# Two of a weight block's four sums made by VectorE, at the head of the block's rests, in a two-layer encoder kernel

### Which function is being tuned?

```python
def squared_relu_mlp(h, w_up, w_down):
    return jnp.square(jax.nn.relu(h @ w_up)) @ w_down
...
x = x + rms_norm(squared_relu_mlp(h, w_up[i], w_down[i]), ffn_post_g[i])
```

### What was edited?

VectorE makes s1 and s2 at the head of `mixed_rest` for a block's first product, after it has waited for both loads of the block and for the last rest of the block two before it. GpSimd waits for these two and makes the other two sums. ScalarE's heads of s1 and s2 wait for a new semaphore; its heads of s4 and of w11 - w21 wait for GpSimd.

```diff
--- before.py
+++ after.py
@@ -132,8 +132,9 @@
 MIXED_UNITS = 2 * (CHUNKS - 1)
 P_A11, P_T2, P_T1, P_T3, P_A21, P_T4, P_A22 = range(PRODUCTS)
 BANK_OF = (0, 1, 2, 3, 0, 3, 2)
-SUMS, FIRSTS, JOINS = 4, 2, 4
-SUM_OF = {P_T2: 2, P_T1: 1, P_T3: 4, P_A22: 3}
+SUMS, PLAIN_SUMS, FIRSTS, JOINS = 2, 2, 2, 4
+SUM_OF = {P_A22: 1, P_T3: 2}
+PLAIN_SUM_OF = {P_T1: 1, P_T2: 2}
 FOLDED = 7
 NEVER = 9
 UPPER, LOWER = slice(0, HALF), slice(HALF, KT)
@@ -347,6 +348,7 @@
         lo_front = sem("lo_front")
         mixed_loaded = [sem(f"mixed_loaded{j}") for j in range(4)]
         mixed_sum = sem("mixed_sum")
+        plain_sum = sem("plain_sum")
         mixed_hi = sem("mixed_hi")
         mixed_lo = sem("mixed_lo")
         product_done = sem("product_done")
@@ -685,10 +687,7 @@
                     s2_sb, s1_sb, s4_sb = [mixed_temp(b, t) for t in range(3)]
                     if b > 1:
                         pool.wait_ge(mixed_lo, of_block(b - 2, PRODUCTS, P_A22 + 1, ii))
-                    nc.gpsimd.tensor_tensor(s1_sb, w21, w22, ALU.add).then_inc(mixed_sum, 1)
-                    pool.wait_ge(mixed_sum, of_block(b, SUMS, 1, ii))
-                    nc.gpsimd.tensor_tensor(s2_sb, s1_sb, w11, ALU.subtract).then_inc(mixed_sum, 1)
-                    pool.wait_ge(mixed_sum, of_block(b, SUMS, 2, ii))
+                    pool.wait_ge(plain_sum, of_block(b, PLAIN_SUMS, PLAIN_SUMS, ii))
                     nc.gpsimd.tensor_tensor(s4_sb, w12, s2_sb, ALU.subtract).then_inc(mixed_sum, 1)
                     nc.gpsimd.tensor_tensor(w21, w11, w21, ALU.subtract).then_inc(mixed_sum, 1)
 
@@ -756,6 +755,8 @@
 
                 if i in SUM_OF:
                     act.wait_ge(mixed_sum, of_block(b, SUMS, SUM_OF[i], ii))
+                elif i in PLAIN_SUM_OF:
+                    act.wait_ge(plain_sum, of_block(b, PLAIN_SUMS, PLAIN_SUM_OF[i], ii))
                 else:
                     act.wait_ge(mixed_loaded[2 * (b % 2) + (i != P_A11)], ii * 32 + 16 * (b // 2 + 1))
                 if after_unit is None:
@@ -1276,8 +1277,24 @@
                 nc.vector.tensor_tensor(w_lo[:, g % 4], raw[:, g % 4], w_hi[:, g % 4].bitcast(f32),
                                         ALU.subtract).then_inc(w_lo_ready, 1)
 
+            def plain_sums(b, ii):
+
+                upper, lower = quarters(2 * (b % 2)), quarters(2 * (b % 2) + 1)
+                s2, s1 = [mixed_temp(b, n) for n in range(2)]
+                if b % (2 * MIXED_UNITS) == 0:
+                    dve.wait_ge(folded_lo, FOLDED * (b // (2 * MIXED_UNITS) + 1))
+                if b > 1:
+                    dve.wait_ge(mixed_lo, of_block(b - 2, PRODUCTS, P_A22 + 1, ii))
+                for j in range(2):
+                    dve.wait_ge(mixed_loaded[2 * (b % 2) + j], ii * 32 + 16 * (b // 2 + 1))
+                nc.vector.tensor_tensor(s1, upper[:, :, P:2 * P], lower[:, :, P:2 * P], ALU.add).then_inc(plain_sum, 1)
+                dve.wait_ge(plain_sum, of_block(b, PLAIN_SUMS, 1, ii))
+                nc.vector.tensor_tensor(s2, s1, upper[:, :, 0:P], ALU.subtract).then_inc(plain_sum, 1)
+
             def mixed_rest(b, i, ii=0):
 
+                if i == P_A11:
+                    plain_sums(b, ii)
                 dve.wait_ge(mixed_hi, of_block(b, PRODUCTS, i + 1, ii))
                 nc.vector.tensor_tensor(slot(w_lo, i), mixed_source(b, i), slot(w_hi, i).bitcast(f32),
                                         ALU.subtract).then_inc(mixed_lo, 1)
```

### Where does the old version spend its time?

How to read it: one execution, slowest core, us unless ns; L and a number is a source line. 1 busy time by engine, 2 the same in 40 slices (tenths; PEclk the granted TensorE clock), 3 DMA queues, 4 the chain that set the end, 5 groups by cost and what they waited for, 6 DMA issues and landing times.

```text
span 1873.4 us, 28170 instructions
## 1 busy us (share of the span) xinstructions
PE 1845.3 (98%) x10762; PEld 1587.8 (85%) x10762; DVE 1158.4 (62%) x1647; ACT 815.8 (44%) x1433; POOL 379.1 (20%) x303
## 2 busy tenths in 40 slices
PE   9999999999999999999999999999999999999997
PEld 7885578889889889898889888897888898989897
DVE  6967966644787557677642366625474368857474
ACT  5216865434546354552123522225553455435361
POOL 0430006400032315104310033300200000522311
PEclk9999999999999999999999999999999999999999
DMA  4330024403233222322231122320351123233331
GB/s 167 124 101 12 1 68 147 146 12 92 78 102 111 93 101 90 124 68 90 90 115 54 46 90 91 102 68 33 137 180 57 60 76 103 79 114 101 100 113 45
DMA packets 99059, 167.73 MB, mean 90 GB/s; under 512 B 5632, under 2 KB 32384, under 8 KB 98688
## 3 DMA queue, kind: packets, MB, share of 16 engines
q1 hardware_dynamic: 98944, 166.15, 27.3%
HBM read 164.03 MB, written 2.10 MB: 89 GB/s over the span
## 4 chain that ended last, share of the span: by engine, by line
PE 62%; DVE 3%; issue 2%; ACT 2%; DVEq 0%; ACTq 0%
PE ps L1976 43%; PE ps L2016 8%; PE ps L2045 4%; PE ps L2138 1%; PE ps L2269 1%; DVE w_lo L1282 1%; PE ps L2278 1%; PE ps L2284 1%; PE ps L2335 1%; PE ps L2343 1%; PE ps L2265 1%; DVE w_lo L1276 0%; PE ps L2071 0%; DVE ff_lo L1290 0%; DVE y_sb L1463 0%
## 5 line engine op out<-in xcount | busy, mean ns | idle before, releaser
L1276 DVE TENSOR_TENSOR w_lo<-raw,w_hi 128x1024 fp32r<-128x1024 f32 x256 | 332.5, 1322 | 235.7 <-ACT w_hi L753 234.1
L753 ACT ACTIVATE w_hi<-raw 128x1024 fp32r<-128x1024 f32 x256 | 264.6, 1058 | 346.4 <-PE ps L1976 334.8
L1976 PE MATMUL ps<-act_hi,w_lo 128*128 128x512 f32 x860 | 341.2, 397 | 2.0 <-DVE act_lo L1427 1.6
L1976 PE MATMUL ps<-act_lo,w_hi 128*128 128x512 f32 x864 | 337.4, 391 | 0.0
L1976 PE MATMUL ps<-act_hi,w_hi 128*128 128x512 f32 x860 | 336.1, 391 | 0.0
L1976 PEld LDWEIGHTS ps<-act_hi,w_lo 128*128 128x128 f32 x860 | 162.3, 189 | 39.1 <-issue 2.5
L1976 PEld LDWEIGHTS ps<-act_lo,w_hi 128*128 128x128 f32 x864 | 163.1, 189 | 34.8 <-issue 1.7
L1976 PEld LDWEIGHTS ps<-act_hi,w_hi 128*128 128x128 f32 x860 | 162.3, 189 | 33.8
L1976 PE MATMUL ps<-ff_lo,w_hi 128*128 128x512 f32 x448 | 174.5, 389 | 0.0
L1976 PE MATMUL ps<-ff_hi,w_hi 128*128 128x512 f32 x448 | 174.5, 389 | 0.0
L1976 PE MATMUL ps<-ff_hi,w_lo 128*128 128x512 f32 x448 | 174.5, 389 | 0.0
(11 more groups left out here) (252 smaller groups left out, 4045.2 us busy)
## 6 DMA issues: line engine op xcount, KB each, us to landing
raw<-in_db_w_qkv SPq DMA_DIRECT2D x72, 512.0 KB, 3.6
raw<-in_w_up SPq DMA_DIRECT2D x64, 512.0 KB, 3.8
raw<-in_w_down SPq DMA_DIRECT2D x64, 512.0 KB, 3.6
raw<-in_xa_wkv SPq DMA_DIRECT2D x32, 512.0 KB, 3.6
raw<-in_da_w_qkv SPq DMA_DIRECT2D x24, 512.0 KB, 3.9
raw<-in_xa_wq SPq DMA_DIRECT2D x16, 512.0 KB, 4.3
raw<-in_xa_wo SPq DMA_DIRECT2D x16, 512.0 KB, 3.7
raw<-in_da_w_o SPq DMA_DIRECT2D x8, 512.0 KB, 3.6
```

Of the source, the lines that this page charges most:

```text
L753: nc.scalar.activation(w_hi[:, g % 4], raw[:, g % 4], ACT.Copy).then_inc(w_hi_ready, 1)
L1276: nc.vector.tensor_tensor(w_lo[:, g % 4], raw[:, g % 4], w_hi[:, g % 4].bitcast(f32), ALU.subtract).then_inc(w_lo_ready, 1)
L1976: last = nc.tensor.matmul(ps[:, s + m, 0:width], left, right, start=(k == 0 and n == 0 and not early), stop=(k == KT - 1 and n == 2))
```

### How long did it take before?

| | |
|---|---|
| time, median of three runs | 1875.35 us (1875.17 to 1875.69) |
| the profiled execution's own time | 1875.17 us |
| its span | 1873.4 us |
| PE busy | 1845.3 us, 98% |
| DVE busy | 1158.4 us, 62% |
| ACT busy | 815.8 us, 44% |
| POOL busy | 379.1 us, 20% |
| chain that ended last | PE 62%, DVE 3%, issue 2%, ACT 2% |

### Faster or slower?

Run time went up by 0.54%.

The kernel became slower: 1884.78 us (median of six runs) against 1874.48 us (median of six runs of the kernel before, taken beside it). The ratio is 1.0054, with a 95% interval of 1.0043 to 1.0065, or 8 to 12 us.

What follows compares the result with a forecast made beforehand. TensorE was taken to bound the kernel, waiting for VectorE's second join in the mixed units. New waits of 9 + 5 us less 10.4 us gave about +3 us, taken as +1.6: 1877 us, range 1867 to 1887.

Steps and rivals of the forecast that it cites:

- What bounds the kernel, and where the change acts: Mixed units: TensorE bounds the kernel; its instruction waits 10.4 us in nine places, all for VectorE's second join.
- The mechanism between the joins: In 18 of 24 blocks two VectorE sums (1.45 us) and a rest meeting GpSimd's sum make the second join 0.5 us late.
- The lag in the third block: Last of the three blocks in each group: ScalarE's later heads add some 0.8 us, six times, 5 us.
- The new waits, 9 + 5 us: TensorE at the second join: 0.5 us late 18 times, 9 us, plus 5 us from ScalarE's later heads, six times.
- The waits that go, 10.4 us: Old collisions of VectorE's rests with GpSimd's sums, worth up to 10.4 us, mostly go as GpSimd's sums are halved.
- The sum, +3 us, shaded to +1.6 us: Whole kernel: 9 + 5 - 10.4, about +3 us, taken as +1.6 since part of ScalarE's lag may be absorbed.
- no measurable change: Whole kernel: time within 0.2% of the kernel before, forecast at 1877 us, chance 0.33.
- slower had been given the largest chance: Whole kernel: slower by over 0.2%, chance 0.38, against 0.29 for faster by over 0.2%.
- The shading: Whole kernel: about +3 us lowered to +1.6 us, since part of the lag from ScalarE's later heads may be absorbed.
- The way to clearly slower: Between the joins: GpSimd precedes the first rest too, both rests take 1.78 us, second join about 1.2 us later, about 1898 us.

### Why the prediction came out as it did

The main cause: VectorE's two sums were put into its queue between the first and the second join of a block (the additions that put its products together), where TensorE has 3.9 us to give, and there one of GpSimd's remaining sums also blocks the second rest (an operand minus its high part, 1.62 us in place of 0.68). The second join, for which TensorE's sixth product waits, then ends 4.41 us after the first began, and TensorE stops in 18 of 24 blocks, for 11.2 us in all, where it stopped 5 times for 5.3 us before. The six groups of four blocks, each counted from its first product to the plain unit behind it, took 7.8 us more. With VectorE's sums cut to one column in 128 TensorE didn't stop at all and the kernel took 1873.2 us; with GpSimd's sums cut so it took 1876.8 us; with GpSimd's full sums merely held back until the second rest was made, 1879.7 us; the kernel before took 1875.05 us beside these, and the change had cost 10.3 us.

- *What bounds the kernel, and where the change acts* (TensorE, and its wait for the second join): right. The wait vanished and the loss with it when VectorE's sums were short.
- *The mechanism between the joins* (two sums of 0.68 us, a first rest that still runs free, a second rest that meets GpSimd's sum): right, item by item. The prediction had the second join end 4.35 us after the first began and each block 0.5 us late; measured were 4.41 us, and waits of 0.33 to 0.50 us in the first two blocks of a group.
- *The lag in the third block* (0.8 us more, through ScalarE's later heads): about right in size: 0.9 to 1.2 us were waited there, 0.55 to 0.9 us more than in a group's first block. That it comes through ScalarE was not shown by itself.
- *The new waits, 9 + 5 us*: measured 11.2 us, a little less.
- *The waits that go, 10.4 us*: this is the term that was mis-sized. The old lag did go: VectorE's first join in a group's third block had come 1.7 to 3.9 us later behind TensorE's product than in the first block, and after the change 0.5 to 0.6 us later. But the line in the profile adds up the multiplications' waits and those of the weight loads at the same stops; the multiplications alone had 5.3 us in five places. It was also taken for granted that a wait saved is as much time saved. With VectorE's sums short, going from 5.3 us of waits to none shortened the six groups by 2.2 us (239.64 to 237.44 us).
- *The sum, +3 us, shaded to +1.6 us*: measured +10.3 us. With 11.2 less 5.3 us the same sum gives +5.9 us; by the lengths of the groups it is +7.8 us. The likeliest time, 1877 us, was 8 us too low, and no measurable change was the wrong forecast; it was the width of the range, 1867 to 1887 us, that held the time, and slower had been given the largest chance. The shading (part of the lag would be absorbed) went the wrong way: the new waits did come out 2.8 us below the 14, but the old ones were 5.1 us less than the 10.4 taken off.
- *The way to clearly slower* (GpSimd gets ahead of the first rest too, about 1898 us): did not occur. The first rest took 0.68 us and GpSimd's sum stretched to 1.61 us.

The 7.8 us of the groups lie just below the interval of the loss (8 to 12 us). The rest, about 2.5 us of the median, stays open: outside the groups the profiled executions differ by dips of the granted clock, 3.0 us in favour of the change before 100 us and 1.6 us against it near 940 us, and one profile of each kernel doesn't show how often these fall in the other executions.

### What carries over to other kernels?

Work moved to an engine with a low busy share (62% here) can still cost time, if it lands in that engine's queue ahead of an operation the bounding engine waits for: count the stretch from the releasing event to that operation, item by item, against the slack (3.9 us here), and include what another engine's overlapping work adds. Two costs that each fit into the slack can overrun it together; in the first two blocks of each group taking away either one removed the stops, in the third only taking away VectorE's sums did. And when a waits view is summed for a gain, see whether two queues of one engine list the same stop, and compare starts with starts: a wait counted from the end of a pipelined matmul is shorter than the time lost.

### What did the runs show that was not expected?

TensorE's pace inside the groups is not constant at a granted clock of 1.00. With VectorE's sums short it never waited, and a group took 39.57 us six times over; the last group before the change had no wait either and took 39.22 us:

```profile
1774.77:1813.99 39.22, 39.22 (x338) 39.18 (x336) 30.71 (x44) 26.12 (x41) 11.88 (x8) 1.00 0.30 95
```

By the start times of the matmuls, 28 of them take 3.30 us in a row at the one pace and 3.17 us at the other. The faster pace set in only at a block's sixth or seventh product: mostly behind a stop, but in three groups of the kernel before without one.

So the listed waits and the time lost are two things. Take the even pace of the run with short sums, 0.1178 us from start to start, and count as a stop what any distance over 0.16 us exceeds it by. After the change the stops cost 15.8 us and the faster pace gave back 5.8, which makes the 10.0 us by which the groups were longer (247.43 less 237.44); before, 6.9 and 4.7 make 2.2 us. With GpSimd's sums held back it was 7.6 and 2.3, with GpSimd's sums short 4.5 and 1.1: the first had 0.7 us more of stops than the kernel before and the second 2.4 us less, and yet their groups took 3.1 and 1.2 us longer, because the faster pace gave less back. Why the pace has two levels was not looked into.
